# Latent attention's value products: once per head pair over all 512 queries instead of once per query tile

### Which function is being tuned?

```python
def blocked_attention(q, k, v, scale):          # q, k: 8 heads of 96; v: 8 heads of 64; 512 tokens
    ...
    def one(qblk):                              # 128 queries
        logits = jnp.einsum('bqhd,bkhd->bhqk', qblk, k,
                            preferred_element_type=jnp.float32) * scale
        p = jax.nn.softmax(logits, axis=-1).astype(v.dtype)
        return jnp.einsum('bhqk,bkhd->bqhd', p, v)
```

### Which lines change?

For the latent branch the value products are skipped at the query tiles 0 to 2. At the last query tile of a head pair, 8 products (4 key tiles, 2 heads) are issued, each over all 512 queries. The order of the plan, the buffers, the banks and the other engines' lists stay as they were.

```diff
                         last.then_inc(acc_done, 1)
                     return
+                if br == "mla":
+                    if qb < TB - 1:
+                        return
+                    wait_acc_bank(pe, a)
+                    for kt in range(TB):
+                        for hp in range(2):
+                            c0 = P * g + 64 * hp
+                            last = pe.matmul(ACC[bank_of[a]][64 * hp:64 * hp + 64, :], v_mla[:, kt, c0:c0 + 64], buf[:, hp, kt, :],
+                                             start=(kt == 0), stop=(kt == TB - 1))
+                    last.then_inc(acc_done, 1)
+                    return
                 if qb == 0:
                     wait_acc_bank(pe, a)
                 ps = ACC[bank_of[a]]
```

### What does the profiler show before the change?

The page is one execution under the profiler, slowest core; times in us unless marked ns, Lnnn a source line. Parts: engine busy times, 40 slices in busy tenths (PEclk is TensorE's granted clock), DMA queues, the critical chain, the costliest instruction groups (busy, mean ns, idle before and its releaser), DMA issues.

```text
span 1091.0 us, 12551 instructions
## 1 busy us (share of the span) xinstructions
PE 965.8 (89%) x4995; PEld 590.7 (54%) x4995; DVE 443.3 (41%) x757; ACT 312.5 (29%) x573; POOL 36.1 (3%) x30
## 2 busy tenths in 40 slices
PE   5899999987999999999998199999997999888884
PEld 4788776855677888888775033333332333323221
DVE  3631577676673324344522703232332232323224
ACT  4722556544664332334333001010100010100004
POOL 0180000000000000000000000000000000000000
PEclk9999999988999999999999599999998999999998
DMA  9422110213100632232296699999999999999992
GB/s 283 146 85 89 52 65 20 63 39 116 39 2 2 162 111 98 96 102 91 79 420 273 231 369 426 428 381 432 425 431 427 429 427 428 427 429 429 427 424 90
DMA packets 55461, 258.88 MB, mean 237 GB/s; under 512 B 4317, under 2 KB 33402, under 8 KB 42746
## 3 DMA queue, kind: packets, MB, share of 16 engines
q1 hardware_dynamic: 53978, 253.56, 58.9%
q0 software_dynamic: 1152, 4.19, 1.1%
q10 hardware_dynamic: 288, 0.53, 0.2%
HBM read 254.08 MB, written 4.19 MB: 237 GB/s over the span
## 4 chain that ended last, share of the span: by engine, by line
PE 68%; DMA 16%; DVE 8%; ACT 4%; issue 3%; SPq 1%; ACTq 0%; DVEq 0%; POOLq 0%
PE bank L1301 13%; PE bank L1024 10%; PE bank L1026 10%; PE bank L1025 10%; DMA gu_w<-in_w_up 8%; PE bank L1326 8%; DMA gu_w<-in_w_gate 3%; DMA down_w<-in_w_down 3%; PE bank L1282 2%; PE bank L1067 2%; PE bank L1101 2%; PE bank L1058 2%; PE bank L1154 1%; PE bank L1156 1%; PE bank L1155 1%
## 5 line engine op out<-in xcount | busy, mean ns | idle before, releaser
L1301 PE MATMUL bank<-gu_w,xs_t 128*64 128x512 f32 x1024 | 232.6, 600 | 16.4 <-DMA gu_w<-in_w_gate 15.3
L1301 PEld LDWEIGHTS bank<-gu_w,xs_t 128*64 128x64 f32 x1024 | 70.8, 138 | 161.1 <-issue 137.4
L1385 DVE TENSOR_TENSOR w_lo<-w_raw,w_hi 128x2048 fp32r<-128x2048 f32 (+4 forms) x71 | 97.4, 1372 | 143.0 <-ACT w_hi L784 142.9
L1024 PE MATMUL bank<-nt_hi,w_hi 128*128 128x512 f32 x336 | 135.5, 403 | 3.6 <-DVE nt_lo L1545 1.9
L1026 PE MATMUL bank<-nt_hi,w_lo 128*128 128x512 f32 x336 | 131.2, 390 | 0.0
L1025 PE MATMUL bank<-nt_lo,w_hi 128*128 128x512 f32 x336 | 131.0, 390 | 0.0
L1326 PE MATMUL bank<-down_w,hidden_t 128*64 128x512 f32 x480 | 112.4, 619 | 13.5 <-DMA down_w<-in_w_down 7.5
L1639 DVE TENSOR_TENSOR h_tok<-bank,h_tok 128x512 f32<-128x512 f32 x120 | 74.4, 681 | 25.8 <-PE bank L1282 25.8
L784 ACT ACTIVATE w_hi<-w_raw 128x2048 fp32r<-128x2048 f32 (+4 forms) x71 | 80.5, 1137 | 10.5 <-PE bank L1156 7.4
L1326 PEld LDWEIGHTS bank<-down_w,hidden_t 128*64 128x64 f32 x480 | 34.3, 142 | 80.9 <-issue 66.0
L1024 PEld LDWEIGHTS bank<-nt_hi,w_hi 128*128 128x128 f32 x336 | 63.1, 188 | 21.8 <-issue 9.2
(11 more groups left out here) (257 smaller groups left out, 1349.9 us busy)
## 6 DMA issues: line engine op xcount, KB each, us to landing
gu_w<-in_w_gate SPq DMA_DIRECT2D x32, 2048.0 KB, 26.9
gu_w<-in_w_up SPq DMA_DIRECT2D x32, 2048.0 KB, 32.5
down_w<-in_w_down SPq DMA_DIRECT2D x30, 2048.0 KB, 19.7
w_raw<-in_w_in SPq DMA_DIRECT2D x22, 1024.0 KB, 5.0
w_raw<-in_w_mem_kv SPq DMA_DIRECT2D x4, 1024.0 KB, 10.2
w_raw<-in_w_out SPq DMA_DIRECT2D x4, 1024.0 KB, 4.9
last_down<-in_w_down_last SPq DMA_DIRECT2D x4, 1024.0 KB, 23.9
x_tok<-in_x SPq DMA_DIRECT2D x4, 512.0 KB, 11.9
```

The costliest lines, as they stand in the source:

```text
L1024: pe.matmul(ps, l_hi, r_hi, start=(k == 0), stop=False)
L1301: last = pe.matmul(bank[m][CAP * hf:CAP * hf + CAP, :], xs_t[:, 4 * c + k, rows], gu_w[i][2 * m + c][:, k, HALF * hf:HALF * hf + HALF], st ...
L1385: dve.tensor_tensor(w_lo[j % 2][:, part], w_raw[j % 2][:, part], w_hi[j % 2][:, part].bitcast(F32), ALU.subtract).then_inc(w_lo_ready, end ...
```

### How fast was the old version?

| | |
|---|---|
| measured time, median of 3 | 1096.83 us (1095.10 to 1099.57) |
| the profiled execution's own time | 1092.84 us |
| its span in the trace | 1091.0 us |
| TensorE busy | 965.8 us (89%) |
| VectorE busy | 443.3 us (41%) |
| ScalarE busy | 312.5 us (29%) |
| mean granted TensorE clock | 0.968 of full speed |
| value products of the latent attention | from 286.7 to 340.9 us of the span |
| DMA | 237 GB/s over the span |

### Faster or slower?

New time over old: 1.0094, so slower.

The kernel became slower: 1106.56 us (median of 8, 1101.52 to 1110.28) against 1096.55 us (median of 8, 1090.69 to 1100.29), a ratio of 1.0094 with a 95% interval of 1.0066 to 1.0121. That is +10.0 us, where 1100.8 us and at most 1104 us were forecast.

A forecast was written before the change was run, and what follows sets the result against it. TensorE was taken to bound the latent attention, and VectorE and ScalarE the cycles without values. Terms of -4.4, -1, +7.8 and +1.6 us gave +4.0 us, forecast 1100.8 us, between 1097 and 1104 us.

The forecast's parts named there:

- TensorE bounds the stage: 3.64 us per cycle without a gap: Latent attention before the change: scores and transposes 2.62 us plus values 1.02 us fill each TensorE cycle.
- A cycle without values takes 3.1 us, eight of them give back 4.4 us: Undisturbed cycles between blocks: VectorE and ScalarE's fixed order sets 3.1 us, gaining 0.55 us each, -4.4 us in all.
- The first head pair gives back 1 us: First head pair's cycles, which share TensorE with the value projection: perhaps -1 us.
- Three blocks cost 2.6 us each: Three blocks inside the latent attention stage: 2.62 + 3.61 - 3.64 = 2.6 us each, +7.8 us.
- The last block costs 1.6 us: Stage's end: the last block stands alone where two query tiles took 1.97 us, +1.6 us.
- The sum: Whole change: the terms for relieved cycles, first head pair, three blocks and last block add up to +4.0 us.
- The way to the other side: Latent attention: TensorE bounds eleven cycles without values at 2.62 us, returning 11.2 against 9.4 us added; about 1095 us.

### Why was the prediction wrong?

The latent attention works in cycles, one per query tile of a head pair; four cycles make a head pair. A narrow set is the eight value products of a cycle over its 128 queries. The change leaves the narrow sets out and issues in every fourth cycle a block, eight products over 512 queries.

The main cause of the slowdown is that the wide value products stand in one piece on TensorE. Nothing covers the piece, and the cycles it relieves give almost nothing back: a head pair took 17.08 us instead of 14.69. With the very same wide products issued one key tile per cycle (and the split of the sum moved behind them) a head pair took 14.74 us and the kernel 1096.61 us, ratio 1.0021 (1.0002 to 1.0041), against 1.0094 (1.0066 to 1.0121) as changed. The second cause is TensorE's clock at the end of the stage.

- **"TensorE bounds the stage: 3.64 us per cycle without a gap" was right** for the kernel before. The wide form's own time was right too: 3.58 us for eight products where 3.61 was expected. The page "TensorE: Matmul & The Clock Gate" of the Trainium skill, section "Back-to-back issue gap", gives N / 2.4 + 2.5 ns for an isolated matmul of N columns at the full clock; by it an estimate for 16 records of 512 columns is 3.45 us, and the trace has 3.58, 224 ns per record. The Trainium skill gives there 131 ns for a matmul of 512 columns in a sustained stream, which this trace does not show.
- **"A cycle without values takes 3.1 us, eight of them give back 4.4 us" was the step that failed.** With 12 of the 16 narrow sets left out of the kernel before and nothing in their place, a head pair took 14.51 us instead of 14.69, so 0.18 us came back of 3.06. From the last set of the first head pair to that of the third, with six relieved cycles between them, that is 0.34 us (30.05 against 30.39 us), where the forecast had 3.3. I had summed one loop of VectorE and ScalarE and taken it for the whole chain. In the changed kernel the three cycles took 3.26, 3.81 and 3.31 us, and the one with the block 6.69 instead of the forecast 2.62 + 3.61: 17.08 us for a head pair where the forecast comes to 15.5. The sum left out three things. First the handovers: the two plain cycles took 0.16 and 0.21 us more than 3.1. Then the split of the previous head pair's sum (0.60 and 0.69 us), which was hidden under TensorE before and made one cycle 3.81 us. And VectorE's copy of the group's last unit (0.69 us) and the transposes behind it (0.63 us), which must end before the block and took 0.46 us more than the cycle had been given. There was also a second loop of the same length: the three score banks let the next scores start only behind an exponential. With ScalarE's copy taken out of the first loop, maximum followed maximum in 3.23 us all the same.
- **"The first head pair gives back 1 us" was wrong.** From the last key projections (269.54 us before) to its fourth set of values it took 29.72 us before and 29.76 us with the narrow sets left out (273.88 to 303.64): nothing came back.
- **"Three blocks cost 2.6 us each" was right.** A head pair took 17.08 us with the block and 14.51 without, 2.57 us more. With the twelve narrow sets computed as well it was 17.24 us: 3.06 us of extra TensorE work cost 0.16, so TensorE's amount of work is not what bounds the changed kernel.
- **"The last block costs 1.6 us" was short.** The end stretch, from the scores of the fifteenth cycle to the projection, took 16.54 us instead of 11.48, 5.1 us more. With the narrow sets computed beside the blocks the granted clock stayed at 1.00 there and the stretch took 14.06 us, 2.6 us more than before: 1.5 us is the block's form (3.51 against 1.97 us for the two narrow sets), and the other 1.0 us is one narrow set ahead of it. In the changed kernel VectorE's last copy and its handover (0.94 us, 353.28 to 354.22) stand in the open at that place; before, they ran under a narrow set. The remaining 2.5 us go with the granted clock, which fell to 0.52 after TensorE had been busy for 2.19 of 3.91 us, so that the last block took 5.58 us instead of 3.58 and the transposes ahead of it ran at half speed. A second profile of the changed kernel showed it again (clock 0.50, block 5.51 us); with the last head pair narrow the clock stayed at 1.00 and the stretch took 11.50 us. The page "TensorE: Matmul & The Clock Gate" of the Trainium skill says in its section "What's actually happening" that the array's clock is throttled by default and that activity releases it; these traces agree, with a clock of 1.00 at the end where the narrow sets kept TensorE busy and 0.52 and 0.50 where they were gone.
- **The sum.** I had -4.4 us for eight relieved cycles, -1 for the first head pair, +7.8 for three blocks and +1.6 for the last one, in all +4.0 us. Two of the eight relieved cycles lie in the end stretch, so by place this is -1 in the first head pair, -3.3 + 7.8 from the first block to the end of the third, and +0.5 at the end. The traces have 0, -0.3 + 7.7 and +5.1, in all +12.4 us (37.74 + 16.54 against 30.39 + 11.48, which is 12.41). The timed medians have +10.0 us, and the ratio's interval is 7 to 13 us. The two profiled executions differ by more, 17.5 us in span: 4.0 us lie ahead of the stage (269.54 and 273.50), where the two kernels do the same. TensorE's projections followed directly on the stage, so its delay was passed on: its end lay 18.7 us later (341.13 and 359.81), the first matmuls of the expert stage 19.2 us (626.64 and 645.83).
- **The way to the other side** that I named, TensorE bounding eleven relieved cycles at 2.62 us, would have given back 11.2 us. The 0.18 us of 3.06 that came back with the narrow sets left out rule it out.

Open remains a stretch ahead of the first value products. In three of eight profiles (the changed kernel, twice, and the one that computes the narrow sets beside the block) the first latent scores ran at half speed, 2.93 us instead of 1.64 to 1.67, with a granted clock of 0.50 from 274 to 281 us. In the profiled execution of after the time to the first block of values was 32.03 us instead of 29.72 to the fourth set for this reason. The kernels with the block and ScalarE's other order, and with the last pair narrow, did not show it. The value products begin later than that, and no run isolates the cause or shows how many of the timed executions have it.

### What carries over to other kernels?

Fewer, larger instructions of the same total time are no gain by themselves: ask what the other engines have to work on while the large one runs, and keep it in pieces that fit the cycle. Work removed from the busiest engine gives back only the distance to the next loop, here 0.18 of 3.06 us; so follow every loop that returns to the same instruction (buffer waits, work that was hidden so far, handovers) before a gain is booked. A cheap test is to leave the work out and put nothing in its place.

### What did the runs show of the hardware that was not expected?

- An engine that was busy for 89% of the span, and for 3.64 of 3.64 us of a cycle in this stage, had almost nothing to give: with 12 narrow sets of 1.02 us left out the kernel took 1097.54 us, ratio 1.0024 (1.0002 to 1.0045).
- Less work on TensorE made later work slower. With the narrow sets left out, near the end of the stage the granted clock was 0.53 in the next 3 us after TensorE had been busy for 2.27 of 4.00 us; with them, at 3.58 of 4.00 us busy, it stayed at 1.00.
- What a wide product costs depended on what stood beside it. Between scores and transposes a narrow set of 16 records of 128 columns took 1.02 us and a wide key tile, 4 records of 512 columns, 1.01 us. In one block of 16 records the wide ones took 3.58 us, 0.90 us per key tile, and two narrow sets in one piece took 1.97 us.
